# Hybrid encoder trunk, two layers on one core: the modulation as dot products on VectorE, the last attention tiles beside the z projections

### Which function is being tuned?

```
mod = silu(c) @ w_ada + b_ada                  # (group, 3*D): per layer, two vectors c
shift, scale, gate = split(mod, 3)
h = rms_norm(x, ln_g) * (1 + scale) + shift
q, k, v of branches A (4 heads), B (4 x 2 heads), C (4 heads x 3 groups) = h @ w_in[...]
ya, yb, yc = differential, neighbourhood, dilated attention
for i, y_i in (A, B, C):
    z = h @ w_in[z_i];  g = h @ w_in[g_i]
    merged += sigmoid(g) * ((y_i * silu(z)) @ w_br[i])
x = x + gate * (merged @ w_out)
```

### What does the change do?

The a units are gone, and with them `w_ada`, `mod_row`, `mod_new`, `modulate` and their semaphores. All of the modulation but the first layer's shift and scale is computed by dots: 48 in layer 0 (strips 0 to 23), 16 in layer 1 (its gate, strips 16 to 23), 64 where there were 30. `dot_hosts` places them, one per unit, in the last free units before unit 87 of a layer: in layer 0 units 11 to 86 (nine in A, where there were ten; none in unit 8), in layer 1 units 65 to 86 of that layer. The mix pieces move from units 60 to 99 into units 87 to 119, and in seven of these units stand two. SyncE loads `c_rows` once per layer and 32 strips (0.5 MB each) in the place of 15 strips and six blocks of 1.5 MB.

Tiles 3, 4 and 5 of head 3 are now opened in z0, z1 and z2 (`DRAIN = 3`). Since ScalarE still needs the exponential table there, it takes z0 and z1 out of their banks by Copy into `swished`; in unit z3 it loads the table, applies Silu to the two kept ones (`curve_kept`), and takes z2. The gates, high and low parts of z0, z1 and z2 come together: gates and high parts in z3, low parts in z4. `swished` has four buffers where `sig` and `prod` had two each. z0's weight piece is split in the last two q units.

```diff
 def layer_units(l):
-    assert len(ada) == 3
-    out.extend(ada)
     out.extend(("z", l, "C", n) for n in range(8))
 def opened(u):
-    if u[0] == "a":
-        n = AT[u] - AT[("q", u[1], "C", 3, 2, 5)]
-        if n > 0:
-            return (u[1], "C", 3, 2 + n)
+    if u[0] == "z" and u[3] < DRAIN:
+        return (u[1], "C", 3, 3 + u[3])
+STRIPS = [(0, s) for s in range(24)] + [(1, s) for s in range(FIRST, 24)]
+DOTS = [(*s, g) for s in STRIPS for g in range(2)]
+MIX_FROM = 39
+MIX_TWICE = (53, 54, 55, 56, 59, 69, 70)
+DRAIN = 3
+def dot_hosts(l, n):
+    busy = range(AT["q", l, "B", 3, 0, 4], AT["q", l, "C", 0, 0, 2] + 1)
+    free = [i for i in range(AT["q", l, "A", 1, 0, 2], AT["q", l, "C", 0, 0, 0] + MIX_FROM) if i not in LOW_IN and i not in busy]
+    return free[len(free) - n:]
...
+        def gated_in(u):
+            if u is None or u[0] != "z" or u[3] < DRAIN - 1:
+                return []
+            return [(*u[:3], i) for i in range(0 if u[3] == DRAIN - 1 else u[3], u[3] + 1)]
...
             def take(u):
-                    if i >= 2:
-                        act.wait_ge(*yz_ready.at((*u[:3], i - 2)))
-                    act.activation(sig[:, i % 2, 0:m], ps_proj[:, bank:bank + m],
-                                   ACT.Silu).then_inc(*act_read.inc(u))
+                    if i in (2, 3):
+                        act.wait_ge(*pt_ready.at((l, "C", HEADS - 1, TILES - 4 + i)))
+                    if i >= 4:
+                        act.wait_ge(*yz_lo_ready.at((*u[:3], i - 4)))
+                    act.activation(swish_of(u), ps_proj[:, bank:bank + m],
+                                   ACT.Copy if i < DRAIN - 1 else ACT.Silu).then_inc(*act_read.inc(u))
...
-                if opens_gates(u):
+                if u[0] == "z" and u[3] == DRAIN:
                     act.preload_act_table_set("silu_and_others")
-                if u1 is not None and u1[0] == "z" and not opens_gates(u1):
+                    for i in range(DRAIN - 1):
+                        curve_kept(("z", l, "C", i))
+                if u1 is not None and u1[0] == "z" and u1[3] >= DRAIN - 1:
                     take(u1)
```

More of the change, by code:

```diff
@@ L117, in layer_units @@
 def layer_units(l):
-    out, ada = [], [("a", l, e) for e in range(ADA_FIRST[l], ADA_GROUPS[l])]
+    out = []
     def head(kind, h, g=0):
@@ L388, with mix_units @@
 assert len(LOW_IN) == len(SPLIT_IN)
[L389 to L393, removed]
+def dot_hosts(l, n):
+    busy = range(AT["q", l, "B", 3, 0, 4], AT["q", l, "C", 0, 0, 2] + 1)
+    free = [i for i in range(AT["q", l, "A", 1, 0, 2], AT["q", l, "C", 0, 0, 0] + MIX_FROM) if i not in LOW_IN and i not in busy]
+    return free[len(free) - n:]
+DOT_AT = {d: n for l in range(DEPTH) for d, n in zip([d for d in DOTS if d[0] == l], dot_hosts(l, sum(d[0] == l for d in DOTS)))}
+assert len(DOT_AT) == len(DOTS)
+DOTS_IN = {}
+for _d, _n in DOT_AT.items():
+    DOTS_IN.setdefault(_n, []).append(_d)
 def strips_after():
-    out, s = {}, 3
+    out, s = {}, 0
     for p in PIECES:
-        if p[0] != "q" or p[1] or p[5] != 1 or BEFORE_IN_SLOT[p] is None:
+        if p[0] != "q" or p[5] != 1 or BEFORE_IN_SLOT[p] is None:
             continue
         now = LAST_USE[BEFORE_IN_SLOT[p]] + 1
-        while s < STRIPS and DOT_AT[s - 3, 1] <= now:
-            assert DOT_AT[s, 0] > now, (p, s)
+        while s < len(STRIPS) and STRIPS[s][0] == p[1] and AT["q", p[1], "A", 1 + p[1], 0, 0] <= now:
+            if s >= 3 and DOT_AT[(*STRIPS[s - 3], 1)] > now:
+                break
+            assert DOT_AT[(*STRIPS[s], 0)] > now, (p, s)
             out.setdefault(p, []).append(s)
             s += 1
-    assert s == STRIPS
+    assert s == len(STRIPS)
     return out
 STRIPS_AFTER = strips_after()
+ROWS_BEFORE = {p: STRIPS[n[0]][0] for p, n in STRIPS_AFTER.items()
+               if n[0] in (0, STRIPS.index((1, FIRST)))}
+def mix_units():
+    first, out = [], {}
+    for at in range(MIX_FROM, 72):
+        first += [at] * (2 if at in MIX_TWICE else 1)
+    for at, piece in zip(first, MIX_PIECES):
+        out.setdefault(at, []).append(piece)
+    assert len(first) == len(MIX_PIECES)
+    return out
+MIX_IN = mix_units()
 SPLIT_ORDER = [p for n in range(len(UNITS)) for p in
@@ L1341, in turn_unit @@
                     pe.wait_ge(*turned_out.at(TURNED_BEFORE[("t", u)]))
[L1342 to L1350 removed]
+                pe.wait_ge(*qk_ready.at(u))
+                pe.transpose(ps_tr[:, 0:P], qk[:, 0:P], ident[:])
+                op = pe.transpose(ps_tr[:, P:2 * P], qk[:, P:2 * P], ident[:])
                 op.then_inc(*turned_t.inc(("t", u)))
@@ new lines, in turn_out @@
+                if kind == "B" and t < 4:
+                    first, step = (((t - 1) * P + 64, P - 64) if t in (1, 2) else (3 * P, -3 * P) if t == 0
+                                   else (2 * P + 64, P))
+                    v = qkv[h % 2][:, 0, :]
+                    act.activation(bass.AP(v.tensor, v.offset + first, [v.ap[0], [step, 2], [1, 64]]),
+                                   ps_tr[:, 0:P].rearrange("p (g j) -> p g j", g=2), ACT.Copy)
+                    act.activation(dst[:, 1, :], ps_tr[:, P:2 * P], ACT.Copy).then_inc(*turned_out.inc(("t", u)))
+                    return
@@ L1894, in _ @@
                         park(l, kind)
-                if u1 is not None and u1[0] == "z" and u1[2] == "C":
-                    gated_high(u1)
+                for z in gated_in(u1):
+                    gated_high(z)
                 if u[0] == "z" and u[2] == "C":
@@ L2510, in _ @@
                         move_low(l, i)
-                if u3 is not None and u3[0] == "a":
-                    modulate(u3)
                 if n in LOW_IN and u[0] == "z" and u[2] == "C":
@@ L2519, in _ @@
                     item_begin(u1)
-                if u1 is not None and u1[0] == "z":
-                    gate(u1)
-                if u2 is not None and u2[0] == "z" and u2[2] == "C":
-                    gated_low(u2)
+                for z in gated_in(u1):
+                    gate(z)
+                for z in gated_in(u2):
+                    gated_low(z)
                 if u1 is not None and u1[0] == "s":
```

223 lines of the change are left out of this document (82 added, 141 removed).

### Where does the old version spend its time?

How to read it: one execution, slowest core, us unless ns; L and a number is a source line. 1 busy time by engine, 2 the same in 40 slices (tenths; PEclk the granted TensorE clock), 3 DMA queues, 4 the chain that set the end, 5 groups by cost and what they waited for, 6 DMA issues and landing times.

```text
span 2311.7 us, 41882 instructions
## 1 busy us (share of the span) xinstructions
PE 2277.0 (98%) x15260; PEld 2133.0 (92%) x15260; DVE 1679.9 (73%) x4632; ACT 1118.4 (48%) x3067; POOL 58.3 (3%) x103
## 2 busy tenths in 40 slices
PE   7999999999999999999999999999999999999999
PEld 5888989999998999999888899899999989999998
DVE  7898888787765666676578867777877656576772
ACT  5667565434444444334357665744444354343440
POOL 0010110000000000000000102100000000000000
PEclk9999999999999999999999999999999999999999
DMA  7312321111112233322521112121111223332223
GB/s 286 117 47 69 111 91 61 58 57 60 57 68 100 82 119 120 101 96 66 163 81 36 57 62 54 49 83 60 56 58 35 83 85 116 106 114 97 88 92 118
DMA packets 77179, 199.76 MB, mean 86 GB/s; under 512 B 12080, under 2 KB 33200, under 8 KB 74544
## 3 DMA queue, kind: packets, MB, share of 16 engines
q1 hardware_dynamic: 60816, 171.34, 21.7%
q10 hardware_dynamic: 16160, 25.75, 3.1%
HBM read 176.07 MB, written 18.88 MB: 84 GB/s over the span
## 4 chain that ended last, share of the span: by engine, by line
PE 87%; DVE 7%; ACT 3%; issue 2%; DMA 0%; SPq 0%; DVEq 0%; ACTq 0%
PE ps_proj L1100 52%; PE ps_score L1144 11%; PE ps_pt L1144 9%; PE ps_pt L1293 2%; PE ps_score L1277 2%; PE ps_pv L1329 1%; PE ps_score L1261 1%; PE ps_pv L1310 1%; PE ps_tr L1344 1%; DVE top L2181 1%; PE ps_tr L1345 1%; PE ps_pv L1323 1%; DVE gained L2116 1%; ACT probs L1707 1%; DVE w_lo L2491 1%
## 5 line engine op out<-in xcount | busy, mean ns | idle before, releaser
L1100 PE MATMUL ps_proj<-w_hi,act_hi 128*128 128x384 f32 x1824 | 632.4, 347 | 5.9 <-DVE act_lo L2305 3.6
L1100 PE MATMUL ps_proj<-w_hi,act_lo 128*128 128x384 f32 x1824 | 612.2, 336 | 0.0
L1100 PE MATMUL ps_proj<-w_lo,act_hi 128*128 128x384 f32 x1824 | 611.8, 335 | 0.0
L1100 PEld LDWEIGHTS ps_proj<-w_hi,act_hi 128*128 128x128 f32 x1824 | 342.8, 188 | 10.8 <-ACT act_hi L1554 8.1
L1100 PEld LDWEIGHTS ps_proj<-w_lo,act_hi 128*128 128x128 f32 x1824 | 343.3, 188 | 0.0
L1100 PEld LDWEIGHTS ps_proj<-w_hi,act_lo 128*128 128x128 f32 x1824 | 342.5, 188 | 0.0
L2110 DVE TENSOR_REDUCE ssq<-square 128x2 f32<-128x256 f32 (+1 forms) x228 | 95.4, 418 | 182.8 <-ACT square L1652 181.9
L1652 ACT ACTIVATE square<-ps_proj 128x256 f32<-128x256 f32 x228 | 88.1, 386 | 256.9 <-PE ps_proj L1100 256.6
L2491 DVE TENSOR_TENSOR w_lo<-w_raw,w_hi 128x1536 fp32r<-128x1536 f32 (+3 forms) x105 | 169.7, 1617 | 20.7 <-ACT w_hi L1478 20.0
L1478 ACT ACTIVATE w_hi<-w_raw 128x1536 fp32r<-128x1536 f32 (+2 forms) x104 | 144.2, 1387 | 43.7 <-DMA w_raw<-in_w 20.2
L2399 DVE TENSOR_TENSOR s_lo<-s_raw,s_hi 128x512 fp32r<-128x512 f32 x224 | 150.8, 685 | 9.3 <-ACT s_hi L1810 7.5
(11 more groups left out here) (264 smaller groups left out, 5077.5 us busy)
## 6 DMA issues: line engine op xcount, KB each, us to landing
w_raw<-in_w SPq DMA_DIRECT2D x80, 768.0 KB, 5.6
s_raw<-in_w_gate SPq DMA_DIRECT2D x96, 256.0 KB, 3.2
w_raw<-in_w SPq DMA_DIRECT2D x24, 512.0 KB, 3.6
wb_raw<-in_w_branch SPq DMA_DIRECT2D x24, 512.0 KB, 3.7
w_ada<-in_w_mod SPq DMA_DIRECT2D x6, 1536.0 KB, 7.2
first_ada<-in_w_first SPq DMA_DIRECT2D x8, 1024.0 KB, 12.6
w<-in_w_gate SPq DMA_DIRECT2D x32, 256.0 KB, 3.7
strip<-in_w_strip SPq DMA_DIRECT2D x15, 512.0 KB, 8.0
```

What stands on the lines that cost most here:

```text
L1100: op = pe.matmul(out, sta[s](k), mov[m](k), start=(k == 0 and n == 0), stop=(k == chunks - 1 and n == 2))
```

### What were the times without the change?

| | |
|---|---|
| median of 3 runs | 2313.59 us |
| the profiled execution | 2313.52 us, its span 2311.7 us |
| TensorE matmul (PE) busy | 2277.0 us, 98% |
| VectorE (DVE) busy | 1679.9 us, 73% |
| ScalarE (ACT) busy | 1118.4 us, 48% |
| GpSimd (POOL) busy | 58.3 us, 3% |
| TensorE's granted clock | 1.00 in every stretch |
| chain that ended last | PE 87%, DVE 7%, ACT 3%, issue 2% |

### What happened to the run time?

Change in run time: -0.5%.

The changed kernel takes **2302.59 us** (median of 6 runs, 2301.58 to 2303.57), beside 2314.22 us for the kernel before on the same chip (6 runs): a ratio of 0.995, 95% interval 0.9939 to 0.9961. The profiled execution took 2302.37 us, its span is 2300.6 us; the one before had 2311.7.

The account below looks back on a forecast made before the run. TensorE was taken as the bound (matmuls fill 98% of the span). Per layer 6.28 - 0.7 - 1.3 = 4.3 us less, twice 8.6, from 2313.5 us: forecast 2304.9 us, range 2301.2 to 2309.5 us.

Parts of the forecast that it names:

- the wait at z4: TensorE waits at z4 for ScalarE to take z2, 3.4 against 2.1 us after z3's last weight turning: 1.3 us a layer.
- rival 1: No wait at z4, since ScalarE is early or the kept Silus overlap more: 2302.3 us; chance 0.14.
- TensorE loses 6.28 us a layer: Products with w_ada (4.17 us) and turnings of mod_row (2.11 us) go from TensorE in each layer.
- Together 0.7 us: Cost coming back per layer: 0.3 us for three cuts in z2 to z4's projections, 0.4 for three groups' score starts.
- rival 2: The table load in z3 drains ScalarE, making the wait at z4 2.7 us: 2307.7 us; chance 0.08.
- Behind the wait 0: ScalarE's 4.3 us of added work and VectorE's gates and low parts after z4 cost TensorE nothing; upper bound 2 us a layer.
- Rival 3: ScalarE or VectorE is late for z6's weights or first Strassen products: up to 2 us more a layer, 2308.9 us; chance 0.12.
- The dots 0: 34 more dots of 1.28 us in C's heads cost nothing, hidden by VectorE's wait for ScalarE's square.
- rival 5: Slower: VectorE becomes the bound in C's heads, 0.49 us a dot, 16.7 us for 34: 2321.6 us; chance 0.04.
- rival 4: The a units covered latency at z0's low part, so TensorE's savings return as idle: about 2311 us, no change; chance 0.08.
- A's loss stays: The 4.92 us that ten dots cost in layer 0's A heads stays, since nine remain there.
- What would show it: Expected trace signs, among them 19.5 to 20 us from z0's to z2's first product instead of 25.69.

Follow-up runs that it names:

- narrow_a: The kernel before, with a units multiplying only the first 128 of 384 columns of each group of w_ada: 2311.75 us (0.9989).
- two_loads: The changed kernel, with the table of exponentials loaded once more ahead of the Silu table in unit z3: 2306.36 us (0.9971).
- take_first: The changed kernel, with ScalarE taking z2 right behind the table load, ahead of the two kept tiles' Silus: 2303.06 us (0.9956).
- half_dots: The changed kernel, with half a dot (512 of 1024 columns) added ahead of each of 34 dots in C's heads: 2303.05 us (0.9957).
- dots_twice: The changed kernel, with each of the 34 dots in C's heads behind unit 12 done twice: 2311.42 us (0.9991).
- dots_later: The changed kernel, with mix pieces paired in C's last 20 units and dots moved later, eight of them out of A's heads: 2297.54 us (0.9935).

### Why was the prediction right, and where its sum was off?

The direction, the range, the wait at z4 and its queue were right. The time is 2.3 us below the forecast because one term of the sum was wrong in size and in sign, and it came to rest on rival 1's price by luck: the wait that rival 1 denies is there in both layers.

- **TensorE loses 6.28 us a layer**: the rows are gone, and the third set was like the second. Right.
- **"Together 0.7 us" comes back**: this is the step that failed. The cuts were right: the first product behind one takes 0.31 us to the next start (721.59 - 721.28), where 0.23 is usual, and the three units got 0.33 us longer for 0.3 forecast. But I took 0.14 us for each of three groups' starts from a pair of rows for narrow score products, and applied it to the wide ones of tiles 4 and 5; and I priced a unit from its first product to the next group, and left out its other edge. The groups take 2.62, 2.72, 2.49, 1.35 and 0.80 us after, and took 2.77, 3.00, 2.69, 1.44 and 0.89: 0.81 us less, not 0.4 more. z0's first product also follows the last q product 0.09 us closer (717.18 - 717.00 against 718.49 - 718.22).

  The kernel before had the right price in its own trace. These are the groups of tiles 3 and 4 in an earlier head of C, with q products on both sides:

```profile
530.40 0.86 PE L1261 MATMUL ps_score<-qkv 128*32 128x256 f32 x16
...
533.02 0.42 PE L1100 MATMUL ps_proj<-w_hi,act_hi 128*128 128x384 f32 x1
...
537.29 0.81 PE L1267 MATMUL ps_score<-qkv 128*128 128x256 f32 x4
...
540.01 0.42 PE L1100 MATMUL ps_proj<-w_hi,act_hi 128*128 128x384 f32 x1
```

  They take 2.62 and 2.72 us, as the same two do after the change, and 2.77 and 3.00 where they stood between products with `w_ada`. narrow_a shows that the columns of those products don't matter for it. So the neighbour's kind sets the length; which property of it does (it is multiplied with 32 columns of `c_wide`, the scores behind it start further apart, the product behind the turnings starts 0.18 us later) is not shown.

  Sum of a layer, from the start of the last q product (718.22 before, 717.00 after) to the first Strassen product: -6.28 - 0.81 - 0.09, + 0.02 for z0's first six products, + 0.33 for the three cuts, + 1.43 for z4's late start (1.55 us behind z3's last product at 743.43, where 0.12 is usual) and + 0.12 for the product behind it, is -5.28 us. Measured are 50.98 and 45.70 us, -5.28. The last stage gives 5.37 because the turning that it starts from comes 0.10 us later behind the last q product. The term of 0.7 us was thus 0.55 us of gain, 1.25 off, and the wait cost 1.55 us, 0.25 more than forecast, the other way.
- **The wait at z4, 1.3 us**: 1.27 in both layers, by the queue that was named. Right in its mechanism; two_loads and take_first moved it by what the terms say (2.56 and 0.45 us). From start to start it is 1.4 us, as shown above. Rivals 1 and 2 fall.
- **Behind the wait 0**: right, with 0.68 us of room at z6, and only because the wait stood ahead of it. Rival 3 named the place, z6's weights, but it needed the wait gone. ScalarE was busy for 13.69 of the 17.72 us from z4 on, where I had reckoned with 19.4 of 25.2.
- **The dots 0**: right, in the new places. I said that this hangs on 0.42 us of idle per unit; half_dots and dots_twice show that several units share some 2 us of room, so rival 5 was further away than I had it.
- **The a units as cover**, rival 4: right for the kernel before, by narrow_a (two of three shortened units gave nothing back), but not for the change, which puts other products there.
- **A's loss stays**: right, 105.83 us; dots_later shows that it was the dots.
- **What would show it**: the stretch to z2's first product "19.5 to 20 us" was a slip. z2 starts at 731.16, 13.98 us after z0, since three of the five groups now stand behind it. The stage as a whole has to be compared.
- The rest of the 11.6 us between the medians is scatter. Of the 11.1 us between the two profiles, 10.7 come from the last stages and 1.0 from the start of the program, and 0.7 went between layer 0's first Strassen product and layer 1's last turning, 0.4 of it a wait that the next but one section names.

### What carries over to other kernels?

A wait can hide the next one. Removing 1.27 us at z4 alone gave 0.65 us, because the chain of ScalarE and VectorE behind it ran on during the pause and was due 0.68 us later; find the next deadline of the queue before pricing the removal, and move its step first. Price a unit that goes with both its edges, from rows of the same kind of neighbour. And work that an in-order engine does beside the bound costs by how far it may fall behind over several units: neither its idle in one unit nor its mean busy share gave the point where it starts to cost, a half and a whole extra dot did, read unit by unit.

### Not expected of the hardware

**The start of the program scatters by 1.8 us.** The first turning of q and k of layer 0 began at 56.07 us before and at 55.03 after, and at 54.70 to 56.46 us in the profiles of the nine experiments. In eight of the eleven, TensorE's first products of 384 columns take 0.52 us each, in three 0.34. In six of the eight the granted clock is down to 0.50 (the level of 1.2 GHz) for some 3 us around these products, and back at 1.00 (2.4 GHz) behind them; in the three it is 1.00 throughout. In the other two of the eight, the kernel before and the one with two loads, the record says 1.00 although the products are as slow, and why is open. The kernel before (first fence) had the products of 0.52 us, the one after those of 0.34:

```profile
22.98 0.52 PE L1179 MATMUL ps_proj<-w_hi,act_lo 128*128 128x384 f32 x1
23.30 0.52 PE L1179 MATMUL ps_proj<-w_hi,act_hi 128*128 128x384 f32 x1
```

```profile
21.99 0.35 PE L1201 MATMUL ps_proj<-w_hi,act_lo 128*128 128x384 f32 x1
22.17 0.34 PE L1201 MATMUL ps_proj<-w_hi,act_hi 128*128 128x384 f32 x1
```

Starts go 0.32 and 0.18 us apart. The windows of the kernel with z2 taken first, which had 0.52 us too, and of the kernel before show the two records:

```profile
21.00:24.00 3.00, 3.00 (x16) 2.33 (x20) 2.93 (x7) 1.05 (x3) 0.00 (x0) 0.50 1.02 427
```

```profile
21.00:24.00 3.00, 2.68 (x10) 2.63 (x10) 2.90 (x6) 1.56 (x4) 0.00 (x0) 1.00 1.01 419
```

The three with products of 0.34 us reached the first turning at 54.70, 54.98 and 55.03 us, seven of the other eight at 55.77 to 56.46, the eighth at 54.89. Both kinds show with the changed kernel's edits, so I take the 1.04 us for scatter of the execution; of the kernel before only one profile was compared with one of a close relative (narrow_a, with 0.52 us too), which doesn't settle it. **The second scatter** is a wait in the Strassen stage of up to 1.1 us (0.38 us at 842.67 after, for a low part of weights; 0.59 at 847.56 with z2 kept and 1.12 at 2105.48 with two loads, for a sum that stood behind VectorE's wait for a transfer), which comes in one layer or in both. Between them, effects of about 1 us and less can only be read from stages.
